# Local attention inside the delta steps: which engine copies the second head's turned probabilities

**Trace summary.** How to read it: one execution, slowest core, us unless ns; L and a number is a source line. 1 busy time by engine, 2 the same in 40 slices (tenths; PEclk the granted TensorE clock), 3 DMA queues, 4 the chain that set the end, 5 groups by cost and what they waited for, 6 DMA issues and landing times. The chain is left out here.

```text
span 2119.2 us, 33667 instructions
## 1 busy us (share of the span) xinstructions
PE 2068.5 (98%) x14229; PEld 1625.9 (77%) x14229; DVE 1115.4 (53%) x1788; ACT 727.3 (34%) x1344; POOL 352.8 (17%) x291
## 2 busy tenths in 40 slices
PE   7999999999998999999998999999999999999998
PEld 6888885677776787886865667778888888888887
DVE  5774335777775766553525564564424443442443
ACT  5222314344454352231316773443212212321221
POOL 3000002332335541030201314420000000000000
PEclk9999999999998999999999999999999999999999
DMA  6113232000005748412124104221121121111112
GB/s 222 43 50 99 80 100 106 2 2 3 2 2 189 227 143 311 162 40 67 61 70 175 41 2 149 79 60 50 38 62 41 39 61 50 48 45 49 49 36 103
DMA packets 186889, 167.48 MB, mean 79 GB/s; under 512 B 13472, under 2 KB 163828, under 8 KB 186100
## 3 DMA queue, kind: packets, MB, share of 16 engines
q1 hardware_dynamic: 180974, 146.85, 21.7%
q0 software_dynamic: 4784, 17.83, 2.1%
q10 hardware_dynamic: 982, 0.65, 0.1%
HBM read 138.57 MB, written 26.74 MB: 78 GB/s over the span
## 5 line engine op out<-in xcount | busy, mean ns | idle before, releaser
L250 PE MATMUL mix_acc<-mix_hi,w_hi 128*128 128x512 f32 x1040 | 411.8, 396 | 0.0
L252 PE MATMUL mix_acc<-mix_hi,w_lo 128*128 128x512 f32 x1040 | 405.9, 390 | 0.0
L251 PE MATMUL mix_acc<-m_lo,w_hi 128*128 128x512 f32 x1040 | 405.5, 390 | 0.0
L230 ACT ACTIVATE w_hi<-w_stage 128x1024 fp32r<-128x1024 f32 x154 | 162.7, 1057 | 478.4 <-PE mix_acc L252 243.7
L3190 DVE SCALAR_TENSOR_TENSOR hidden<-mix_acc,hidden_conv,hidden 128x1023 f32<-128x1023 f32 x88 | 112.8, 1282 | 251.1 <-ACT hidden L3139 249.6
L238 DVE TENSOR_TENSOR w_lo<-w_stage,w_hi 128x1024 fp32r<-128x1024 f32 x154 | 192.3, 1248 | 97.4 <-ACT w_hi L230 97.3
L250 PEld LDWEIGHTS mix_acc<-mix_hi,w_hi 128*128 128x128 f32 x1040 | 195.5, 188 | 48.2 <-issue 8.2
L252 PEld LDWEIGHTS mix_acc<-mix_hi,w_lo 128*128 128x128 f32 x1040 | 195.6, 188 | 41.7
L251 PEld LDWEIGHTS mix_acc<-m_lo,w_hi 128*128 128x128 f32 x1040 | 195.8, 188 | 39.1
L250 PE MATMUL acc<-h_hi,w_hi 128*128 128x512 f32 x400 | 156.8, 392 | 0.9 <-issue 0.9
L252 PE MATMUL acc<-h_hi,w_lo 128*128 128x512 f32 x400 | 155.8, 390 | 0.0
(11 more groups left out here) (368 smaller groups left out, 3608.1 us busy)
## 6 DMA issues: line engine op xcount, KB each, us to landing
w_stage<-in_w_in SPq DMA_DIRECT2D x48, 512.0 KB, 4.3
w_stage<-in_w_up SPq DMA_DIRECT2D x44, 512.0 KB, 3.7
w_stage<-in_w_out SPq DMA_DIRECT2D x32, 512.0 KB, 4.1
w_ada<-in_w_ada SPq DMA_DIRECT2D x32, 512.0 KB, 5.1
spill<-y_tok POOLq DMA_DIRECT2D x21, 512.0 KB, 5.0
m_resid<-resid_spill SPq DMA_DIRECT2D x2, 4096.0 KB, 15.5
conv_in<-in_w_ada SPq DMA_DIRECT2D x16, 512.0 KB, 5.3
w_stage<-in_w_down SPq DMA_DIRECT2D x16, 384.0 KB, 3.3
```

Source lines behind the costliest of these rows:

```text
L230: nc.scalar.activation(w_hi[:, slot], w_stage[:, slot], ACT.Copy).then_inc(w_hi_ready, 1)
L250: nc.tensor.matmul(acc[:, h, :], w_hi[:, slot, k, :], hi[:, k, tok], start=k == 0, stop=False)
L251: nc.tensor.matmul(acc[:, h, :], w_hi[:, slot, k, :], lo[:, k, tok], start=False, stop=False)
L252: mm = nc.tensor.matmul(acc[:, h, :], w_lo[:, slot, k, :], hi[:, k, tok], start=False, stop=k == kts - 1)
```

**Old kernel.**

| | us |
|---|---|
| median of 3 runs | 2123.32 (2121.33 to 2126.95) |
| the profiled execution | 2121.05 |
| its span in the trace | 2119.2 |

**Computes.**

```python
def gated_delta_rule_chunked(q, k, v, g, beta):
    ...
    t_inv = lax.linalg.triangular_solve(eye + m, ...)      # per chunk
    ...
    def step(state, inp):
        q_i, k_i, u_i, w_i, g_i, a_i = inp
        v_new = u_i - jnp.einsum('bhcd,bhde->bhce', w_i, state)
        o = (jnp.einsum('bhcd,bhde->bhce', q_i * jnp.exp(g_i)[..., None], state)
             + jnp.einsum('bhcs,bhse->bhce', a_i, v_new))
        ...
        return state, o

def windowed_gqa_with_sinks(q, k, v, q_norm_w, k_norm_w, sinks):
    ...
    scores = jnp.einsum('bnqhgd,bnkhd->bnhgqk', qb, kb) * (SWA_HEAD_DIM ** -0.5)
    scores = jnp.where(valid[None, :, None, None], scores, -jnp.inf)
    mx = jnp.maximum(jnp.max(scores, axis=-1, keepdims=True), sink)
    p = jnp.exp(scores - mx)
    denom = jnp.sum(p, axis=-1, keepdims=True) + jnp.exp(sink - mx)
    out = jnp.einsum('bnhgqk,bnkhd->bnqhgd', p / denom, vb)
```

**Modification.** ScalarE copies the turned probabilities of both heads out of the bank; VectorE's copy of the second head is gone. On ScalarE the second copy stands ahead of the exponentials of the next unit, in the slot of the second turn.

```diff
-        s_pt, s_pta, s_ptd = sem("probs_turned"), sem("probs_turned_copied_a"), sem("probs_turned_copied_d_then_weighted")
+        s_pt, s_pta, s_ptd = sem("probs_turned"), sem("probs_turned_copied_a"), sem("second_probs_turned_copied")
...
-                def copy_turned(u):
+                def copy_turned(u, hd):
                     n = len(key_tiles(att_units[u][1])) * P
-                    act.wait_ge(s_pt, 2 * u + 1)
-                    if u:
+                    act.wait_ge(s_pt, 2 * u + hd + 1)
+                    if u and hd == 0:
                         act.wait_ge(s_pv, u)
-                    nc.scalar.activation(prob_t[:, 0, 0:n], ptb[:, 0:n], ACT.Copy).then_inc(s_pta, 1)
+                    nc.scalar.activation(prob_t[:, hd, 0:n], ptb[:, 0:n], ACT.Copy).then_inc(s_ptd if hd else s_pta, 1)
...
                     elif kind == "turn0":
-                        copy_turned(u)
-                    elif kind == "turn1" and u + 1 < NA:
-                        probs(u + 1)
+                        copy_turned(u, 0)
+                    elif kind == "turn1":
+                        copy_turned(u, 1)
+                        if u + 1 < NA:
+                            probs(u + 1)
                     elif kind == "values":
                         copy_out(u)
...
-                def copy_turned(u):
-                    n = len(key_tiles(att_units[u][1])) * P
-                    dve.wait_ge(s_pt, 2 * u + 2)
-                    if u:
-                        dve.wait_ge(s_pv, u)
-                    nc.vector.tensor_copy(prob_t[:, 1, 0:n], ptb[:, 0:n]).then_inc(s_ptd, 1)
-
...
                     if kind == "score":
                         masked(u)
-                    elif kind == "turn1":
-                        copy_turned(u)
```

**Predicted.** The prediction took TensorE to bound the stretch where the change acts. It summed 2123.3 us before, plus 4 us lost, minus 4 us won (3 to 5 estimated), to 2123.5 us as written, range 2116 to 2132.

**After the run.** The edit hardly moved the run time (+0.2%).

| | before | after |
|---|---|---|
| median | 2122.7 us (20 runs, 2119.31 to 2126.95) | 2127.15 us (20 runs, 2122.43 to 2131.67) |
| the profiled execution | 2121.05 us | 2123.18 us |
| its span in the trace | 2119.2 us | 2121.4 us |

The kernel takes 1.002 times as long as before (95% interval 1.0013 to 1.0028): a small loss, clear of noise, inside the 0.3% that the prediction called no change.

A forecast was written before the change was run, and what follows sets the result against it.

The forecast's parts named there:

- the other way to slower: In all 32 units ScalarE copies late, value products wait some 0.3 us more, about 2136 us; slower by over 0.3%: 0.23.
- The stall: Units 4, 13, 22: decay exponentials late behind ScalarE's second copy stall state products about 1.4 us each, 4 us lost.
- The gain: TensorE's weight loads, which waited 15 times, 5.2 us in all, for VectorE's copies: 3 to 5 us won.

**Why the prediction was right, and where its sum was off.**

The prediction expected no change that counts, 2123.5 us, as a balance: about 4 us lost in three stalls of TensorE, 3 to 5 us won where TensorE no longer waits for VectorE's copies. Measured were 2127.15 us against 2122.7, ratio 1.002 (1.0013 to 1.0028). The kind of balance was right, a few stalls against a few waits less. That the time stayed within 0.3% (6.4 us) was in part luck: the three errors of the sum, told below, all ran towards slower. (As written, 2123.3 + 4 - 4 gives 2123.3, not 2123.5; the other way to slower, 4 + 32 x 0.3, gives 2137, not 2136.)

**The main cause of the measured loss** is the order of ScalarE's queue in 3 of 32 units. There the copy of the second head's probabilities, which has to wait for TensorE, and two exponentials behind it stand ahead of the decay exponentials, and TensorE's next products overwrite the bank that these read. TensorE waited 1.6, 1.6 and 1.4 us. With VectorE's copy put back in these three units alone, the stalls were gone and the kernel was slightly faster than before, at the edge of the noise (2120.53 us, ratio 0.9989, 0.9978 to 0.9999). With ScalarE's copy in these three units alone, the same three stalls came, and more than the whole loss (2130.03 us, ratio 1.0032, 1.0019 to 1.0045).

**The stall: right in place, cause and size.** It was worked out from the old timeline as 1.4 us in each of three units, 4 us in all; it measured 1.63, 1.63 and 1.42. In the unit that it was worked out for it measured 1.63; what it fell short by is about the 0.25 us from the end of the last decay exponential (510.31) to the start of the state products (510.56), which the working left out. The idea that it is the waiting in order and not the longer work held: a kernel in which ScalarE only waited for the second turn, with no copy moved, had stalls of 1.18, 1.18 and 1.01 us; one with all copies on ScalarE but the decay exponentials ahead of the other two had 0.45 us in each and took 2123.51 us, ratio 0.9999 (0.999 to 1.0008). That ScalarE runs its instructions strictly in the order of its queue is also what the Trainium skill says (Perfetto Trace Analysis, Tensor Engine Instruction); the trace agrees: ScalarE was idle for 1.22 us ahead of the copy while the exponentials behind it were ready, since without the copy ahead of them they had begun before that turn was through.

**The gain: right in kind, over-sized.** The prediction took 3 to 5 us from the 15 waits of 5.2 us that the weight loads showed. In the trace with VectorE's copy put back in the three units, TensorE kept 2.55 us of it up to 640 us, and lost 0.5 us again behind that, in unit 30. Only in units 1, 10, 19 and 28 was VectorE's copy really late: it stood behind a mask, an addition and a transpose in VectorE's queue, and its removal won 0.54 us each. Elsewhere a shorter wait at the value products was handed on: at 456 and 530 us the 0.24 us won there were lost again at the next chunk's gram products, which wait for VectorE's inverse. Most of the 16.2 us of work taken from VectorE was in the shade of TensorE's inverse products, and more than half of it became waiting for them (14.2 to 23.0 us).

**The term that was missing: the clock behind the stalls.** By stalls and gains alone, the stretch from 392 to 640 us should have lost some 1.9 us: 4.5 us (the three stalls, net of 0.07 us that is won just ahead of each) less the 2.55 us of gains; the traces lost 3.5 us, twice. The difference is a stretch of 3.4 us at half the TensorE clock, once in each of the two traces of the change, behind the second stall in one and the first in the other; at half clock it cost about 1.6 us. With the stalls filled with products that nothing reads (one trace), they remained and the clock did not fall: the stretch lost 1.5 us. The times bear this out only weakly (filled 1.0014, 1.0004 to 1.0025; unfilled beside it 1.0023, 1.0013 to 1.0033). Why the clock falls behind one stall and not behind the next is open. All together, 4.5 - 2.55 + 1.6 and the 0.5 us in unit 30 make 4.0 us; the medians are 4.45 us apart.

The way to slower that the prediction named, 0.3 us in each of the 32 units for ScalarE's late copies (2136 us), happened in one unit only: in unit 30 the copy stood behind the state scaling, and the value products started 0.5 us later than before. Over all units, their wait for the second copy fell from 5.2 to 1.5 us.

**What to carry to other kernels.**

Before moving an operation to a less busy engine, look at what stands behind it in that engine's queue: here a copy of 0.47 us with a wait in front of it pushed back work that TensorE needed, and 3 of 32 copies turned a gain of 0.1% into a loss of 0.2%. Either leave these few with the old engine or put the needed work ahead of the wait. A wait of the bounding engine is not yet what its removal gives (here waits of 5.2 us, and 2.55 us won, 0.5 of it lost again): follow it to the next thing that the engine waits for, since there the time can be handed back.

**What the runs showed that was not expected.**

Between 392 and 640 us the granted clock was full in the trace before, in the two with the stalls removed or cut to 0.45 us, and in the one with the stalls filled. In the three traces with unfilled stalls of 1.6 us it fell to half for 3.4 us behind four of six of them, beginning 0.8 to 1.2 us after TensorE had resumed; behind the three stalls of 1.4 us in the same traces it did not fall. Stalls are not the only occasion: with the waits alone (stalls of 1.0 to 1.2 us) it fell once, 55 us after the second stall, and in the trace before at 644 us, where the attention's last units run. The Trainium skill (TensorE: Matmul & The Clock Gate, What's actually happening) has the clock set by how busy the array has been lately, with the two levels of 1.2 and 2.4 GHz; these traces show the same two levels, and the filled stalls fit it.
